# x2 of the later blocks in on-chip tiles instead of scratch memory, and a five-row U ring throughout, in a hybrid encoder layer

## The chip, the cores and the metric

The kernel runs on one core of a Trainium2 chip. The metric is the device time of one execution in microseconds (us), the median of several. The core has TensorE (PE), VectorE (DVE), ScalarE (ACT), GpSimd (POOL) and SyncE (SP), and 16 DMA engines that move data between memory off the chip and the on-chip memory; SyncE and ScalarE issue plain transfers, GpSimd the gathers by index.

## The reference

One encoder layer in float32 for 256 and 1024 tokens of width 1024, with shared weights. The two sequences are 10 blocks of 128 tokens.

```python
x = x + mixer(x, ...)            # input projection, RG-LRU group and convolution group, W_out
x = x + mem_cross_attn(x, ...)   # 4 heads over 256 memory tokens; the result is called x2 here
x = x + peer(x, ...)             # below
return rmsnorm(x, g_final)

def peer(x, ...):                # T tokens, 8 heads, 16 picks a head: 128 picks a token
    h = rmsnorm(x, g_peer)
    s = scores of h @ w_pq against 2 x 128 sub keys per head
    sv, si = top_k(s, 16)        # on both halves, then the 16 best of 16 x 16 sums
    eidx, gate = ...             # which of 16384 experts, softmax of the scores
    ub, vb = u_tab[eidx], v_tab[eidx]           # 128 rows of 1024 per token, twice
    act = gelu(einsum('td,tkd->tk', h, ub)) * gate
    return einsum('tk,tkd->td', act, vb)
```

## The kernel before

The first part (about 1750 us) computes the mixer for both sequences, products of weights that all blocks share, and the attention and routing of the first blocks. Then comes a steady part, one window for each block b from 3 on, and in it four strands run side by side on different engines:

- GpSimd issues the gathers, four U rows of block b and four V rows of block b-1 in turn (`gather_u` L642, issue L653; `gather_v`, issue L671). A gather fetches one row of 1024 floats for each of the 128 partitions, 0.524 MB. A block has 128 U gathers (one per pick) and 128 V gathers (one per token). U gathers go round a ring of rows (`u_slot`, `U_SLOT` L79): in blocks 0 to 2 it has five rows (`RU`), from block 3 on seven (`RU_WIDE`), the two more being the tiles H[0] and H[1]. Before gather n GpSimd waits for the dot that last used that row (`dot_ready`). The first gather of block 3 also waits until the mixer is done with H (`n == WIDE_U`). V gathers go in groups of four rows, two groups in turn (six in the last block).
- VectorE forms one dot product for each U row (`pick`, L1347): 128 in a block. Between the dots, at places given in turns of six dots by the table `STEADY` (21.3 turns a block), it does its part of the attention and routing of block b+1: `add_attention` at turn 9.5, and in each of four quarters, two turns apart from 12.5 on, `top16` (from L1367), `cand_top` and `experts`, with three, three and six dots between them. Its order is written out by hand; a wait of one item holds back all that stand behind it.
- TensorE accumulates the V rows of block b-1 with its weights (L1975) and does the products of the attention and routing of block b+1.
- ScalarE does the exponentials, norms and copies; SyncE issues the plain transfers in the order of its own list.

x2 of a block is needed twice: at once, for the norm ahead of routing (`front_norm`), and two windows later, in `final_add`, where the PEER result is added. `add_attention(b)` (L1493) leaves x2 in the tile XC. XC is then wanted by `top16`, which keeps its scores and indices there. So SyncE stores x2 to scratch memory (`store_x2` L489), `top16` waits for that store, and `load_x2` (L493) brings it back into the tile E2, for `final_add(b)` (L1538), `final_gain(b)` and `store_y(b)`, after the y of the block before has been stored from E2. In window b SyncE's list is: load x1 of block b+1, load g_final, store y of block b-2, load x2 of block b-1, store x2 of block b+1; each is 0.524 MB.

The parts that the change touches:

Of the kernel before, what the change touches and what calls it, by code (L numbers as in the profile page):

```python
# [9 lines left out]
NB = T // P  # L10
# [9 lines left out]
PICKS = PH * TOPK  # L20
# [33 lines left out]
W_JOBS = [(i, q) for i in range(W_ITEMS) for q in range(4)]  # L54
ITEMS = (Z_ITEMS + len(B_ITEMS) + W_ITEMS, Z_ITEMS + len(B_ITEMS))

RU, RU_WIDE = 5, 7
RV, RV_WIDE = 8, 24
VG, VG_WIDE = RV // 4, RV_WIDE // 4
ZN = 4  # L60
# [13 lines left out]
              slice6=(11.2, 11.7, 12, 13.1), mix=(3.4, 10, 11, 12.9, 14, 15, 16), q=(18, 19, 20, 21))  # L74


WIDE_U = 3 * PICKS
WIDE_V = (NB - 1) * TT
U_SLOT = [n % RU for n in range(WIDE_U)] + [(5, 6, 4, 0, 1, 2, 3)[n % RU_WIDE] for n in range((NB - 3) * PICKS)]  # L79
V_SLOT = [n % VG for n in range(WIDE_V)] + [(2, 3, 4, 5, 0, 1)[n % VG_WIDE] for n in range(TT)]  # L80


# [92 lines left out]
def build(nc, a):  # L175
# [11 lines left out]
    with ctx:  # L187
# [3 lines left out]
        def sem(name):  # L191
            return ctx.enter_context(nc.semaphore(name))
# [40 lines left out]
        qk = QK.rearrange("p (k n) -> p k n", k=KD)  # L233
        vo = VO.rearrange("p (k n) -> p k n", k=KD)
        wp = [w.rearrange("p (k n) -> p k n", k=KD) for w in (WPA, WPB)]
        u_slot += H
        v_slot += [cut(WP_AT + r * D, D) for r in range(RV_WIDE - RV)]
        XC, AC, BC = (cut(SET_AT + i * D, D) for i in range(3))
        first = Attention(XC, AC, BC, bank(4, 2), bank(6, 2))
# [90 lines left out]
            return (bank(6) if b else ACC)[:, 0:P]  # L330

        def x2_tile(b):
            return H[0] if b == 0 else E2

        def g_final(b):
            return BC
# [72 lines left out]
        t3_done, h_ready, h_placed, s_done, s_read, ex_in, ex_out = (sem(n) for n in  # L409
            ("t3_done", "h_ready", "h_placed", "s_done", "s_read", "ex_in", "ex_out"))  # L410
        idx_ready, idx_turned, idxt_ready = (sem(n) for n in ("idx_ready", "idx_turned", "idxt_ready"))
        u_load = [sem(f"u_load{r}") for r in range(RU_WIDE)]
        v_load = [sem(f"v_load{r}") for r in range(VG_WIDE)]
        dot_ready, gelu_ready, a_ready, a_turned, at_ready = (sem(n) for n in
            ("dot_ready", "gelu_ready", "a_ready", "a_turned", "at_ready"))
# [8 lines left out]
        def _(sp):  # L424
# [185 lines left out]
            for b in range(3, NB):  # L610
                if b + 1 < NB:
                    load_x1(b + 1)
                sp.wait_ge(s_done, Q * (b + 1))
                load_final(b - 2)
                store_y(b - 2)
                load_x2(b - 1)
                if b + 1 < NB:
                    store_x2(b + 1)
            load_final(NB - 2)
            store_y(NB - 2)  # L620
            load_x2(NB - 1)
            store_y(NB - 1)
            sp.wait_ge(y_store, 16 * NB)

# [1 line left out]
        @block.gpsimd  # L626
        def _(g):
            g.memset(ident[:, :], 0.0).then_inc(pool_held, 1)
            g.memset(ones512[:, :], 1.0 / (CH * P)).then_inc(ident_ready, 1)
            g.iota(iota[:, :], pattern=[[1, TOPK]], base=0, channel_multiplier=0,  # L630
                   allow_small_or_imprecise_dtypes=True).then_inc(ident_ready, 1)
            g.wait_ge(pool_held, 1)
            g.affine_select(out=ident[:, :], in_=ident[:, :], compare_op=ALU.not_equal, fill=1.0,
                            base=0, pattern=[[-1, P]], channel_multiplier=1).then_inc(ident_ready, 1)
            for c in range(CH):
                g.memset(m0.XP[c][:, 0:A4], 0.0)
                g.memset(m0.XP[c][:, A4 + m0.T:A4 + m0.T + 1], 0.0)
                g.memset(m0.CI[c][:, 0:A31], 0.0)
                g.memset(m0.CI[c][:, A31 + m0.T:], 0.0).then_inc(m0.pads_ready, 1)
            g.memset(ZB, 0.0).then_inc(z_zero, 1)  # L640

            def gather_u(b, k):  # L642

                n = b * PICKS + k
                if k % QP == 0:
                    g.wait_ge(idx_ready, Q * b + k // QP + 1)
                if n >= RU and former(U_SLOT, n) is not None:
                    g.wait_ge(dot_ready, former(U_SLOT, n) + 1)
                if n == WIDE_U:
                    for half in range(2):  # L650
                        g.wait_ge(m1.x1_store[0][half], 16 * (m1.nb // 2 - 1))
                    g.wait_ge(m1.out_done, 4 * m1.nb)
                g.indirect_dma_start(out=u_slot[U_SLOT[n]], out_offset=None, in_=a["u"],  # L653
                                     in_offset=bass.IndirectOffsetOnAxis(ap=IDX[b % 2][:, k:k + 1], axis=0))\
                 .then_inc(u_load[U_SLOT[n]], 16)

            def gather_v(b, tt):

                group = b * TT + tt
                if tt == 0:  # L660
                    g.wait_ge(idxt_ready, b + 1)
                if group == 0:
                    g.wait_ge(s_done, 2 * Q)
                    g.wait_ge(x2_store, 32)
                if former(V_SLOT, group) is not None:
                    g.wait_ge(v_used, former(V_SLOT, group) + 1)
                if group == WIDE_V:
                    g.wait_ge(s_done, Q * NB)
                for quad in range(GROUP):
                    tok = quad * 32 + tt  # L670
                    g.indirect_dma_start(out=v_slot[V_SLOT[group] * GROUP + quad], out_offset=None, in_=a["v"],  # L671
                                         in_offset=bass.IndirectOffsetOnAxis(ap=IDXT[b % 3][:, tok:tok + 1], axis=0))\
                     .then_inc(v_load[V_SLOT[group]], 16)

            for k in range(PICKS):
                gather_u(0, k)
            for tt in range(TT):
                for quad in range(GROUP):
                    gather_u(1, tt * GROUP + quad)
                gather_v(0, tt)  # L680
            for b in range(2, NB):
                for tt in range(TT):
                    for quad in range(GROUP):
                        gather_u(b, tt * GROUP + quad)
                    gather_v(b - 1, tt)
            for tt in range(TT):
                gather_v(NB - 1, tt)
# [3 lines left out]
        def _(act):  # L691
# [208 lines left out]
                            conv_roots(1)  # L900
                    take_b(m, n)

            def front_norm(tiles, b, ssq, rsq, normed):

                act.activation(tiles.AC, tiles.XC, ACT.Square, accum_out=ms)
                act.drain()
                act.activation(rs, ms, ACT.Sqrt, scale=1.0 / D, bias=eps).then_inc(ssq, 1)
                act.wait_ge(rsq, b + 1)
                act.activation(tiles.AC, tiles.XC, ACT.Copy, scale=rs).then_inc(normed, 1)  # L909

            def norm1(b):
                if b < 2:
# [4 lines left out]
                    act.wait_ge(m1.out_took, 4)  # L917
                else:
                    act.wait_ge(x1_load, 16 * (b - 2))
                front_norm(tiles_of(b), b, ss1, rs1, xa_norm)  # L920

            def softmax(b):
                tiles = tiles_of(b)
# [11 lines left out]

            def norm2(b):
                act.wait_ge(x2_ready, b + 1)
                front_norm(tiles_of(b), b, ss2, rs2, xp_norm)

            def keep_h(b):  # L940
                act.wait_ge(t3_done, b + 1)
# [159 lines left out]
        def _(v):  # L1101
# [257 lines left out]
            def top16(b, q):  # L1359

                v.wait_ge(s_done, Q * b + (q + 1))
                if q == 0:
                    v.wait_ge(x2_store, 16 * (b + 1))
                src = score_bank(b, q)
                sets = [(4 * q + j, src[:, j * NK:(j + 1) * NK], AC[:, j * NK:(j + 1) * NK]) for j in range(4)]
# [127 lines left out]
            def add_attention(b):  # L1493
                tiles = tiles_of(b)
                v.wait_ge(xo_done, b + 1)
                v.tensor_tensor(tiles.XC, tiles.XC, tiles.scored, ALU.add).then_inc(x2_ready, 1)

            def norm2(b):
                v.wait_ge(ss2, b + 1)
# [38 lines left out]
            def final_add(b):  # L1538

                v.wait_ge(v_used, (b + 1) * TT)  # L1540
                v.wait_ge(x2t_load, 16 * (b + 1))
                v.tensor_tensor(x2_tile(b), x2_tile(b), ACC, ALU.add).then_inc(y_added, 1)  # L1542

            def final_gain(b):
# [766 lines left out]
```

## Time and profile before

| | us |
|---|---|
| median of 3 runs | 4229.27 |
| lowest and highest | 4224.05, 4232.81 |
| the profiled execution | 4228.06 |
| its span, first to last instruction | 4225.6 |

| engine | busy us | share of the span |
|---|---|---|
| PE | 2445.7 | 58% |
| DVE | 2655.0 | 63% |
| ACT | 584.2 | 14% |
| POOL | 2507.6 | 59% |

| DMA | |
|---|---|
| moved in all | 1500.15 MB |
| by the gathers' queue | 1342.34 MB |
| by SyncE's queue | 147.45 MB |

The profile is of one execution. Busy shares are means over stages with different limits, so they don't tell what sets the end; the slices, the waits of one block and the timeline do. A busy GpSimd is one that writes the descriptors of a gather: the transfer itself comes after. The landing of a gather is the time from its issue until all its parts have arrived.

### The profile page before, as it was taken

How to read it: one execution, taken by the hardware profiler on the slowest of the kernel's cores; microseconds unless marked ns; L12 is line 12 of the kernel's file. 1: busy time of each engine (PE TensorE's matmuls, PEld its weight loads, DVE VectorE, ACT ScalarE, POOL GpSimd, SP SyncE). 2: the span in 40 equal slices, each digit the busy share in tenths (PEclk: the TensorE clock that was granted, in tenths of full speed). 3: DMA queues.
4: the chain of work that ended last, by engine and by line, in shares of the span. 5: the costliest groups of instructions: out<-in, count | busy, mean ns of one | idle time of the engine just before them, and what ended most of it. 6: DMA issues, size and time to landing. Idle time of an engine off the chain costs nothing.

```text
span 4225.6 us, 30994 instructions
## 1 busy us (share of the span) xinstructions
PE 2445.7 (58%) x9556; PEld 988.2 (23%) x9556; DVE 2655.0 (63%) x6022; ACT 584.2 (14%) x1197; POOL 2507.6 (59%) x2585
## 2 busy tenths in 40 slices
PE   8998686977743776355355455345445445433345
PEld 6754332354211332021011011011112111100001
DVE  3516697775688854858757756856955955955420
ACT  6222403422101310010000000010010000000000
POOL 0001456743435654677777777777777777777775
PEclk9998797979876797677576578667667767765667
DMA  5325678988977998899999999999999999999998
GB/s 184 136 78 200 235 245 300 370 318 331 362 276 259 361 349 328 337 420 419 419 420 419 417 420 416 412 419 417 412 418 418 409 419 419 412 407 420 420 420 362
DMA packets 408484, 1500.15 MB, mean 355 GB/s; under 512 B 44800, under 2 KB 49280, under 8 KB 400768
## 3 DMA queue, kind: packets, MB, share of 16 engines
q0 software_dynamic: 368640, 1342.34, 80.0%
q1 hardware_dynamic: 33024, 147.45, 9.2%
q10 hardware_dynamic: 6656, 8.39, 0.5%
q8 instruction: 76, 1.25, 0.1%
q14 instruction: 88, 0.72, 0.0%
HBM read 1467.07 MB, written 30.93 MB: 355 GB/s over the span
## 4 chain that ended last, share of the span: by engine, by line
POOL 28%; DMA 22%; DVE 18%; PE 16%; issue 12%; ACT 2%; DVEq 1%; POOLq 0%; ACTq 0%; SPq 0%
POOL arena L671 16%; POOL arena L653 12%; DMA arena<-in_u,IDX 12%; DMA arena<-in_v,IDXT 8%; DVE arena L1347 7%; PE ps L1975 3%; PE ps L2010 3%; PE ps L1958 2%; PE ps L1837 2%; PE ps L1815 2%; DVE arena L1239 2%; DMA vo_scratch<-arena 1%; PE ps L1844 1%; DVE arena L1414 1%; DVE arena L1411 1%
## 5 line engine op out<-in xcount | busy, mean ns | idle before, releaser
L653 POOL DMA_INDIRECT arena<-in_u,IDX x1280 | 1272.2, 994 | 1135.5 <-DVE arena L1347 464.3
L1347 DVE SCALAR_TENSOR_TENSOR arena<-arena,ps 128x1024 f32<-128x1024 f32 x1152 | 1382.0, 1218 | 804.5 <-DMA arena<-in_u,IDX 793.4
L1975 PE MATMUL ps<-arena,ZB 128*32 128x512 f32 x5120 | 976.8, 903 | 1394.7 <-DMA arena<-in_v,IDXT 1379.2
L671 POOL DMA_INDIRECT arena<-in_v,IDXT x1280 | 1233.0, 963 | 557.5 <-issue 377.3
L1975 PEld LDWEIGHTS ps<-arena,ZB 128*32 128x32 f32 x5120 | 194.3, 142 | 2078.2 <-issue 2073.8
L2010 PE MATMUL ps<-arena 128*128 128x512 f32 x1216 | 556.7, 613 | 3.5 <-ACT arena L934 2.2
L987 ACT ACTIVATE ZB<-ACTT 128x4 f32<-128x4 f32 x320 | 62.9, 207 | 2002.1 <-PE ps L1975 1998.8
L2010 PEld LDWEIGHTS ps<-arena 128*128 128x128 f32 x1216 | 234.5, 198 | 346.8 <-issue 340.7
L1815 PE MATMUL ps<-arena 128*128 128x512 f32 (+1 forms) x768 | 285.7, 532 | 8.3 <-ACT arena L765 6.1
L1239 DVE SCALAR_TENSOR_TENSOR arena<-arena,cols 128x256 f32<-128x256 f32 (+3 forms) x480 | 244.5, 546 | 5.1
L1815 PEld LDWEIGHTS ps<-arena 128*128 128x128 f32 x768 | 147.3, 194 | 147.1 <-issue 138.1
L1958 PE MATMUL ps<-arena 128*128 128x512 f32 x320 | 154.4, 641 | 38.6 <-DVE arena L1333 35.4
L1347 DVE SCALAR_TENSOR_TENSOR arena<-arena 128x1024 f32<-128x1024 f32 x128 | 152.1, 1221 | 28.9 <-DMA arena<-in_u,IDX 28.1
L1542 DVE TENSOR_TENSOR arena<-arena,ps 128x1024 f32<-128x1024 f32 x10 | 12.2, 1217 | 163.0 <-PE ps L1975 163.0
L1837 PE MATMUL ps<-arena 128*128 128x256 f32 x512 | 112.4, 380 | 3.3 <-DMA arena<-in_items 2.2
L1837 PEld LDWEIGHTS ps<-arena 128*128 128x128 f32 x512 | 96.6, 190 | 19.7 <-issue 3.3
L1958 PEld LDWEIGHTS ps<-arena 128*128 128x128 f32 x320 | 64.5, 206 | 130.2 <-issue 89.8
L1347 DVE DVE_READ_ACCUMULATOR arena<-arena,ps 128x1 f32 x1152 | 94.6, 82 | 0.0
L2004 PE MATMUL ps<-ident,arena 128*128 128x128 f32 x320 | 58.9, 344 | 55.3 <-ACT arena L909 21.8
L1850 PE MATMUL ps<-arena 128*128 128x512 f32 x128 | 62.5, 632 | 23.8 <-ACT arena L810 9.4
L1844 PE MATMUL ps<-arena 128*128 128x256 f32 x256 | 63.4, 406 | 18.3 <-ACT arena L815 16.3
L1333 DVE SCALAR_TENSOR_TENSOR arena<-ps,small,arena 128x512 f32<-128x512 f32 x40 | 30.0, 749 | 68.9 <-PE ps L1958 68.7
(184 smaller groups left out, 1936.8 us busy)
## 6 DMA issues: line engine op xcount, KB each, us to landing
arena<-in_items SPq DMA_DIRECT2D x56, 1024.0 KB, 5.9
arena<-in_u,IDX POOLq DMA_INDIRECT x1280, 11.9
arena<-in_v,IDXT POOLq DMA_INDIRECT x1280, 10.1
arena<-in_w_out SPq DMA_DIRECT2D x20, 512.0 KB, 7.5
arena<-x_scratch SPq DMA_DIRECT2D x17, 512.0 KB, 6.5
wp_scratch<-arena SPq DMA_DIRECT2D x2, 4096.0 KB, 18.1
arena<-wp_scratch SPq DMA_DIRECT2D x16, 512.0 KB, 7.3
arena<-wp_scratch SPq DMA_DIRECT2D x2, 4096.0 KB, 31.2
```

What stands on the lines that cost most here:

```text
L653: g.indirect_dma_start(out=u_slot[U_SLOT[n]], out_offset=None, in_=a["u"], in_offset=bass.IndirectOffsetOnAxis(ap=IDX[b % 2][:, k:k + 1], ...
L671: g.indirect_dma_start(out=v_slot[V_SLOT[group] * GROUP + quad], out_offset=None, in_=a["v"], in_offset=bass.IndirectOffsetOnAxis(ap=IDXT[ ...
L987: act.activation(z[:, :, 31], turned[:, :, tt], ACT.Copy).then_inc(z_ready, 1)
L1239: return v.scalar_tensor_tensor(y, x, w, y, ALU.mult, ALU.add)
L1347: v.scalar_tensor_tensor(out=u, in0=u, scalar=1.0, in1=h_at(b), op0=ALU.mult, op1=ALU.mult, accum_out=DOT[b % 2][:, k:k + 1])\
L1815: ins = t.matmul(dst[:, 0:size], w[:, k * P:(k + 1) * P], m.HT[:, k, lo:lo + size], start=k == 0, stop=k == KD - 1)
L1837: ins = t.matmul(o[:, half * NMEM:(half + 1) * NMEM], w[:, half * D + k * P:half * D + (k + 1) * P], m.MT[k // 4][:, k % 4, :], start=k == ...
L1844: ins = t.matmul(o[:, half * NMEM:(half + 1) * NMEM], w[:, j * D + dq * P:j * D + (dq + 1) * P], kv[:, 2 * i + j, :], start=j == 0, stop=j ...
L1850: ins = t.matmul(o, kv[:, 2 * i + j, mem:mem + P], w[:, j * D + (q % 2) * BANK:j * D + (q % 2 + 1) * BANK], start=j == 0, stop=j == 1)
L1958: ins = t.matmul(m.out_bank(b, half), lhs, m.WO[grp * CH + c][:, half * BANK:(half + 1) * BANK], start=c == 0, stop=c == CH - 1)
L1975: ins = t.matmul(ACC[32 * quad:32 * quad + 32, half * BANK:(half + 1) * BANK], ZB[:, z + quad * ZW:z + quad * ZW + 32], v_slot[V_SLOT[n] * ...
L2010: ins = t.matmul(dst, lhs[:, k * P:(k + 1) * P], w[k][:, half * BANK:(half + 1) * BANK], start=k == 0, stop=k == KD - 1)
```

## The change

From block 4 on (`KEPT`) `add_attention(b)` writes x2 not to XC but to one of three tiles in turn, H[0], H[1] and E2, and there it stays: the norm reads it from there, `final_add`, `final_gain` and `store_y` use it in place. The stores and loads of x2 for blocks 4 to 9 go, and so do `top16`'s wait for the store and the wait of `final_add` for the load. Before it writes a tile `add_attention(b)` waits until the y of block b-3, which was in that tile, is stored; at block 4 it also waits until the mixer is done with H. H[0] and H[1] are no longer rows of the U ring, which has five rows in all blocks. Blocks 0 to 3 keep their store and load.

```diff
-RU, RU_WIDE = 5, 7
+RU, KEPT = 5, 4
-WIDE_U = 3 * PICKS
-U_SLOT = [n % RU for n in range(WIDE_U)] + [(5, 6, 4, 0, 1, 2, 3)[n % RU_WIDE] for n in range((NB - 3) * PICKS)]
+U_SLOT = [n % RU for n in range(NB * PICKS)]
...
-        u_slot += H
...
         def x2_tile(b):
-            return H[0] if b == 0 else E2
+            return H[0] if b == 0 else E2 if b < KEPT else (H[0], H[1], E2)[(b - KEPT) % 3]
+
+        def attended_tile(b):
+            return x2_tile(b) if b >= KEPT else tiles_of(b).XC
...
                 load_final(b - 2)
                 store_y(b - 2)
-                load_x2(b - 1)
-                if b + 1 < NB:
-                    store_x2(b + 1)
+                if b - 1 < KEPT:
+                    load_x2(b - 1)
             load_final(NB - 2)
             store_y(NB - 2)
-            load_x2(NB - 1)
...
-                if n == WIDE_U:
-                    for half in range(2):
-                        g.wait_ge(m1.x1_store[0][half], 16 * (m1.nb // 2 - 1))
-                    g.wait_ge(m1.out_done, 4 * m1.nb)
...
                 v.wait_ge(s_done, Q * b + (q + 1))
-                if q == 0:
+                if q == 0 and b < KEPT:
                     v.wait_ge(x2_store, 16 * (b + 1))
...
                 v.wait_ge(xo_done, b + 1)
-                v.tensor_tensor(tiles.XC, tiles.XC, tiles.scored, ALU.add).then_inc(x2_ready, 1)
+                if b >= KEPT:
+                    v.wait_ge(y_store, 16 * (b - 2))
+                if b == KEPT:
+                    for half in range(2):
+                        v.wait_ge(m1.x1_store[0][half], 16 * (m1.nb // 2 - 1))
+                    v.wait_ge(m1.out_done, 4 * m1.nb)
+                v.tensor_tensor(attended_tile(b), tiles.XC, tiles.scored, ALU.add).then_inc(x2_ready, 1)
...
                 v.wait_ge(v_used, (b + 1) * TT)
-                v.wait_ge(x2t_load, 16 * (b + 1))
+                v.wait_ge(x2t_load, 16 * min(b + 1, KEPT))
```

`front_norm` on ScalarE takes the tile to read as an argument, XC for the norm ahead of the attention and `attended_tile(b)` for the one ahead of routing.

## Rows read from the trace of the kernel before

**Rows 1.** The page, the span in 40 slices: GB/s that the DMA engines moved.
```profile
GB/s 184 136 78 200 235 245 300 370 318 331 362 276 259 361 349 328 337 420 419 419 420 419 417 420 416 412 419 417 412 418 418 409 419 419 412 407 420 420 420 362
```
**Rows 2.** The page, costliest groups: count, busy us, mean ns, idle before, releaser.
```profile
L653 POOL DMA_INDIRECT arena<-in_u,IDX x1280 | 1272.2, 994 | 1135.5 <-DVE arena L1347 464.3
...
L671 POOL DMA_INDIRECT arena<-in_v,IDXT x1280 | 1233.0, 963 | 557.5 <-issue 377.3
```
**Rows 3.** Windows: us; PE, PEld, DVE, ACT, POOL busy (x); PEclk, DMA share, GB/s.
```profile
2397.00:2727.00 330.00, 164.19 (x674) 49.07 (x674) 223.13 (x525) 22.84 (x60) 242.88 (x257) 0.73 1.02 416
...
3717.00:4035.00 318.00, 114.63 (x514) 22.10 (x514) 157.33 (x259) 12.58 (x41) 235.81 (x251) 0.61 1.02 418
...
2598.70:2715.40 116.70, 53.30 (x220) 14.52 (x218) 108.79 (x339) 4.98 (x13) 86.90 (x92) 0.76 1.02 411
```
**Rows 4.** Timeline of POOL, a calm stretch: start us, us, instruction, [idle before, releaser].
```profile
2520.83 0.94 POOL L671 DMA_INDIRECT arena<-in_v,IDXT  x1 [0.30 <-issue]
```
**Rows 5.** Waits in block 5 (2397 to 2727): us in total, times, longest us.
```profile
DVE arena L1347 <- DMA arena<-in_u,IDX: 84.0, 24, 7.2
...
POOL arena L653 <- DVE arena L1347: 12.3, 16, 2.7
...
DVE IDXT L1536 <- PE ps L2000: 7.4, 1, 7.4
```
**Rows 6.** DMA in block 5: queue's packets, MB, share; issues with median us to landing.
```profile
q1 hardware_dynamic: 720, 2.62, 1.9%
...
arena<-in_u,IDX POOLq DMA_INDIRECT x129, 11.9
...
x_scratch<-arena SPq DMA_DIRECT2D x1, 512.0 KB, 6.7
```
**Rows 7.** DMA from 1640 to 1757 us, the same gather on five rows.
```profile
arena<-in_u,IDX POOLq DMA_INDIRECT x30, 6.4
```
**Rows 8.** Timeline of SP in block 5: y store, x2 load, x2 store.
```profile
2437.16 0.34 SPq L504 DMA_DIRECT2D out<-arena  x1
2443.70 0.32 SPq L497 DMA_DIRECT2D arena<-x_scratch  x1
2556.28 0.32 SPq L491 DMA_DIRECT2D x_scratch<-arena  x1
```
**Rows 9.** Timeline of DVE in the routing part: top16, dots, cand_top, experts, next top16.
```profile
2598.69 0.89 DVE L1367 MAX8 arena<-ps 128x8 f32<-128x128 f32 x4
...
2603.97 1.20 DVE L1347 SCALAR_TENSOR_TENSOR arena<-arena,ps 128x1024 f32<-128x1024 f32 x1
...
2608.54 0.76 DVE L1385 TENSOR_TENSOR arena<-arena 128x256 f32<-128x256 f32 x2
...
2613.76 1.20 DVE L1347 SCALAR_TENSOR_TENSOR arena<-arena,ps 128x1024 f32<-128x1024 f32 x1
...
2617.34 0.20 DVE L1426 CAST arena<-SI 128x64 f32<-128x64 uint32 x1
...
2623.06 1.21 DVE L1347 SCALAR_TENSOR_TENSOR arena<-arena,ps 128x1024 f32<-128x1024 f32 x1
...
2629.91 0.89 DVE L1367 MAX8 arena<-ps 128x8 f32<-128x128 f32 x4
```
**Rows 10.** Timeline: first U gather of block 3; add_attention(4).
```profile
1740.59 0.94 POOL L653 DMA_INDIRECT arena<-in_u,IDX  x1 [0.30 <-issue]
...
1896.51 1.21 DVE L1496 TENSOR_TENSOR arena<-arena,ps 128x1024 f32<-128x1024 f32 x1
```
**Rows 11.** Timeline in block 2, five rows: first dot, freed gather, sixth dot.
```profile
1683.42 1.21 DVE L1347 SCALAR_TENSOR_TENSOR arena<-arena,ps 128x1024 f32<-128x1024 f32 x1
1684.91 0.94 POOL L653 DMA_INDIRECT arena<-in_u,IDX  x1 [11.81 <-DVE arena L1347]
1689.13 1.22 DVE L1347 SCALAR_TENSOR_TENSOR arena<-arena,ps 128x1024 f32<-128x1024 f32 x1
```
**Rows 12.** Waits in the routing part of block 5's window (2598.7 to 2715.4).
```profile
DVE arena L1347 <- DMA arena<-in_u,IDX: 1.7, 3, 0.8
```

More of the change, by code:

```diff
@@ L411, in build @@
         idx_ready, idx_turned, idxt_ready = (sem(n) for n in ("idx_ready", "idx_turned", "idxt_ready"))
-        u_load = [sem(f"u_load{r}") for r in range(RU_WIDE)]
+        u_load = [sem(f"u_load{r}") for r in range(RU)]
         v_load = [sem(f"v_load{r}") for r in range(VG_WIDE)]
@@ L901, in mixer_tail, with front_norm @@
                     take_b(m, n)
-            def front_norm(tiles, b, ssq, rsq, normed):
-                act.activation(tiles.AC, tiles.XC, ACT.Square, accum_out=ms)
+            def front_norm(tiles, x, b, ssq, rsq, normed):
+                act.activation(tiles.AC, x, ACT.Square, accum_out=ms)
                 act.drain()
@@ L908, in front_norm @@
                 act.wait_ge(rsq, b + 1)
-                act.activation(tiles.AC, tiles.XC, ACT.Copy, scale=rs).then_inc(normed, 1)
+                act.activation(tiles.AC, x, ACT.Copy, scale=rs).then_inc(normed, 1)
             def norm1(b):
@@ L919, in norm1 @@
                     act.wait_ge(x1_load, 16 * (b - 2))
-                front_norm(tiles_of(b), b, ss1, rs1, xa_norm)
+                front_norm(tiles_of(b), tiles_of(b).XC, b, ss1, rs1, xa_norm)
             def softmax(b):
@@ L937, in norm2 @@
                 act.wait_ge(x2_ready, b + 1)
-                front_norm(tiles_of(b), b, ss2, rs2, xp_norm)
+                front_norm(tiles_of(b), attended_tile(b), b, ss2, rs2, xp_norm)
             def keep_h(b):
```

## The prediction

> **What bounds the kernel now.** I read the page's slices first, then the costliest groups, then one block of the steady part through the views of windows, DMA and waits, and last the timeline where the work on VectorE is densest. All sums stand against the profiled execution: 4228.06 us, span 4225.6, which is 1.2 us under the median of the runs (4229.27).
>
> In the slices [rows 1] the reader should see where the flat part begins: from the eighteenth slice on the DMA engines move 407 to 420 GB/s, up to the last slice. The groups [rows 2] say what fills them: 1280 gathers of U rows (POOL) and 1280 of V rows, 0.524 MB each. The windows are cut from the first U gather of one block to that of the next [rows 3]: block 5, with routing beside it, takes 330 us, block 9, with none, 318. GpSimd issues a gather every 1.24 us when nothing holds it [rows 4], so 256 gathers are 318 us, and that is 422 GB/s, what the DMA engines also reach at best. So two limits lie on each other: the issuing engine and the DMA engines.
>
> Which of them sets the 330 us? In a block GpSimd waits 12.3 us for dots (16 times), and 318 + 12.3 is 330 [rows 5]. The dots in turn wait for landings, 84 us in 24 times. A U gather lands 11.9 us after its issue [rows 6]; in the more lightly loaded stretch before the flat part it was 6.4 [rows 7]. The 5.5 us between them are backlog in the gathers' queue. So GpSimd runs ahead of the DMA engines until the seven-row ring stops it: the DMA engines bound the block, and the ring only decides how much backlog they have. The other DMA work in a block is five transfers by SyncE, 1.9% of 330 us, so 6.3 us or 1.25 us each [rows 6]; 318 + 6.3 is 324, and the missing 6 us I can't assign to a queue. The Trainium skill, DMA: Bandwidth & Descriptors (Latency and other measured facts), holds two of the 16 DMA engines to be usually slower with gathers issued by GpSimd; since a gather counts as landed only with its last part, that would be a place for those 6 us, and the sum below doesn't use it.
>
> **What it removes.** Six stores (blocks 4 to 9) and six loads of x2: 12 transfers of 0.524 MB. At 1.25 us each, while the backlog never ends, that is 15.0 us less DMA work, and all of it would come off the end. They don't lie in a gap: SyncE issues the store at add_attention and the load 6 us after store_y [rows 8], both in a block that moves 416 GB/s in the mean [rows 3]. If instead GpSimd's issue rate were the bound, they would be worth nothing; these are the two ends, 0 and 15, and I take 15, since the backlog is there.
>
> Waits that go: top16 no longer waits for the store of x2. The store left 42 us before top16 starts (2556.3 against 2598.7, [rows 8, 9]), against 6.7 for such a transfer [rows 6], so nothing is gained. final_add loses its wait for the load, issued a whole block before its use: nothing. SyncE has fewer waits ahead of load_x1 and load_final, but those still go by the end of the block before: nothing.
>
> **What it adds.** add_attention(b) waits on VectorE for the y of block b-3, and behind it stand the dots. That y is stored at 2437.2, and the store of x2, which follows the add at once, at 2556.3, 119 us later [rows 8]: covered, until a y store takes over 100 us. The wait for the end of the mixer (out_done, x1_store) moves from GpSimd to add_attention(4). In the kernel before the first U gather of block 3 goes out behind that wait at 1740.6, and add_attention(4) is at 1896.5 [rows 10]: 156 us of cover. The add writes another tile with the same shape: nothing on VectorE.
>
> **The ring.** Blocks 3 to 9 go from seven U rows to five. Gather n then needs dot n-5. The order on GpSimd is four U, four V, so of a group the first three rows come up again after 9 gathers, 11.2 us, instead of 13.7 us at best with seven. A dot takes 1.22 us and GpSimd follows its end by 0.28 [rows 11]. So landing may take at most 11.2 - 1.5 = 9.7 us before GpSimd is held, where it now takes 11.9. In the calm part of a block (no routing) that costs only backlog: 9.7 is still over 3 us above the 6.4 of an idle queue, the DMA engines stay fed.
>
> In the routing part it is otherwise. The view of windows shows VectorE busy 108.8 of 116.7 us there [rows 3]. Two turns are 12 dots and three bursts: six dots, top16 (2598.69 to 2603.97, 5.3 us), three dots, cand_top (5.3), three dots, experts (5.8) [rows 9]; with 1.14 us from dot to dot 30.2 us, while 24 gathers take 29.8. Top16 to top16 is 31.2 us in this first pair [rows 9]; the part as a whole, 3.75 such pairs in 116.7 us [rows 3], gives 31.1, of which 0.5 is what GpSimd waits anyhow, so I take 30.6 as what the DMA engines allow now. Stepping five rows through it, with L from issue to landing: at the first of the six dots five rows can have landed, the sixth is issued at 1.22 + 0.28 us and can be used at 1.5 + L. Five dots are over after 5.7. The rest of the two turns then follows at VectorE's pace: 1.14 + 5.3 + 3.4 + 5.3 + 3.4 + 5.9. Together 26 + L. (The second row behind top16 and the last one ahead of experts come out at the same time, since each stands behind four V gathers.)
>
> What is L? At 11.9 the two turns would take 38 us, but then the DMA engines are faster than the issue, and the backlog drains within the first pair of turns, at no cost to them. After that L lies between 4.2 (a gather issued at 1684.91 was used by the dot of 1689.13, on five rows, [rows 11]) and the 6.4 of [rows 7]. At 4.2 two turns take 30.2, nothing lost. At 6.4 they take 32.4, 1.8 us lost. I take the middle, 5.3: 31.3, 0.7 lost. Three such pairs a block are 2 us; and as the next block then begins with no backlog, I add 1 us for the dots that wait at its start for the index transpose (VectorE waits 7.4 us for TensorE there now, [rows 5]). 3 us a block, six blocks with routing (4 to 9): 18 us. Bounds: 0 (L 4.2, covered start) and 6 x (1.8 x 4 + 1) = 49 us (L 6.4, four pairs).
>
> **Sum:** 4228.1 - 15 + 18 = 4231, with the 1.2 us to the median 4232.
>
> The Trainium skill, DMA: Bandwidth & Descriptors (Anatomy of one DMA, SWDGE path), gives 2.0 us and bytes over 436 GB/s for one such DMA, an estimate of 3.2 us here. By it L would be under 4.2, five rows would do without any loss, and the time would be that of the first rival; no row here shows a gather that fast.
>
> **Rivals.**
> First, five rows are enough: L is near 4.5 once the backlog is gone, as SyncE's load is lighter too, and the routing pairs stay at 30.2 to 30.6. Then only the saving is left, with at most a few us of loss: 4214 to 4220. For it speaks the row of 4.2 us; against it, that this one gather came after a pause of 12 us and had empty queues ahead of it. Chance 0.26.
>
> Second, the ring costs more than the transfers: L settles at 6.4 or above, since GpSimd still issues at nearly the rate the DMA engines can carry, and each pair of turns loses 1.8 us and more, four pairs a block, six blocks: 43 to 49 us, less 15: 4255 to 4263. It is slower by over 0.2% from L 5.8 on with three pairs (1.2 x 3 + 1 = 4.6 a block, 28 in all). For it: the 6.4 is from slices that move only 328 to 337 GB/s [rows 1]. Chance 0.30. Within it a small part (0.02): the 11.9 us isn't backlog but a delay that stays. Then nine issues take 13.4 us instead of 11.2, four groups of eight gathers (three such steps and one of five issues) 46.4 us instead of 39.7, and seven blocks of 32 groups lose about 370 us. Against that speaks the 6.4 on the same queue.
>
> Third, the transfers were hidden: GpSimd's 1.24 us is the real bound, and its 12.3 us of waits come from bursts on VectorE, not from backlog. Then 0 is saved; five rows move the waits around for 0 to 18 us: 4229 to 4247. For it: 422 GB/s is as much what GpSimd can issue as what the DMA engines can take. Against: the landing time of 11.9. Chance 0.12, half of it within 0.2%.
>
> **How the numbers follow.** Forecast (loss and saving near each other, 4221 to 4238) 0.32, first rival 0.26, second 0.30, third 0.12. A measurement of this kernel can tell 0.2%, 8.5 us, from no change, so faster is below 4220.8 and slower above 4237.7. Faster: the first rival, 0.26. Within: 0.32 + 0.06 + a little of the second's lower edge = 0.40. Slower: 0.34. The forecast alone has 4221 to 4238; the range for 8 in 10 takes in most of the first and the second: 4214 to 4260.
>
> **What would show it.** Landing of U gathers down from 11.9 to 9.7 or less in calm parts, and to 5 to 6.5 in routing. GpSimd's waits for dots up from 12.3 us a block in 16 times to more waits, most of them in the routing part, at the sixth dot of the run of six; VectorE's waits for U landings in the routing part, 1.7 us in 3 times now [rows 12], up to several us, just ahead of the sixth dot. Top16 to top16 at 31.3 us in the second to fourth quarter. SyncE's transfers three a block instead of five. Block 9, with no routing, 1 us shorter. Blocks still at 329 to 331 us. It is wrong if blocks with routing take 327.5 us (no loss by the ring), or 335 and more (L above 6), or if VectorE waits in add_attention.

## The result

| | us |
|---|---|
| changed kernel, median (lowest, highest) | 4277.12 (4272.82, 4280.47) |
| kernel before, on the same chips | 4226.66 (4215.98, 4232.81) |
| ratio, 95% interval | 1.0124 [1.0103, 1.0145] |
| profiled execution of the changed kernel, its span | 4277.7 |

The change makes the kernel 50 us slower. The forecast was 4232, the range ended at 4260.

First the slices of the changed kernel, GB/s, against [rows 1]:

```profile
GB/s 188 133 84 187 257 250 302 373 323 324 356 239 308 356 335 307 349 418 391 399 419 390 395 416 399 382 419 406 385 420 415 380 416 417 383 410 420 419 420 383
```

The flat part is flat no more: of the 22 slices from the eighteenth to the last but one, nine have 380 to 399. The windows, cut from the first U gather of a block to that of the next (columns as in [rows 3]; block 3, block 5, block 9, and the routing part inside the window of block 5):

```profile
1741.00:2090.00 349.00, 164.95 (x674) 49.20 (x674) 237.81 (x572) 22.85 (x60) 244.13 (x257) 0.69 0.98 392
2428.00:2768.00 340.00, 164.64 (x674) 48.54 (x674) 224.34 (x526) 22.84 (x60) 243.40 (x256) 0.72 1.01 400
3779.00:4093.00 314.00, 112.11 (x498) 21.46 (x498) 155.73 (x257) 12.57 (x41) 236.48 (x252) 0.60 1.03 420
2626.00:2749.40 123.40, 54.29 (x219) 15.06 (x217) 109.91 (x340) 4.98 (x13) 85.52 (x90) 0.72 0.99 381
```

Block 5 takes 340 us instead of 330, and its routing part 123.4 instead of 116.7 [rows 3], with the DMA engines at 381 GB/s in it where they had 411. Block 9, without routing, takes 314 instead of 318; its window ends at the last U gather of all and holds 251 gathers, where that of another block holds 256. Block 3 is the worst, 349; before it began at the same time and took this row:

```profile
1741.00:2067.00 326.00, 162.05 (x658) 49.23 (x658) 231.94 (x564) 22.85 (x60) 242.64 (x256) 0.70 1.02 416
```

By the first U gathers of all blocks, block 3 lost 22.1 us, blocks 4 to 8 together 39.1 (1650.1 to 1689.2), block 9 gained 4.5, and the stretch after the last U gather 5.1 (190.3 to 185.2). That is 51.6 of the 52.1 us between the two spans.

The waits and the DMA view of block 5 in the changed kernel (us in total, times, longest; then packets, MB, share, and the median us to landing; against [rows 5, 6]):

```profile
DVE arena L1342 <- DMA arena<-in_u,IDX: 93.0, 32, 5.7
...
POOL arena L648 <- DVE arena L1342: 26.0, 25, 3.9
```

```profile
q1 hardware_dynamic: 432, 1.57, 1.1%
...
arena<-in_v,IDXT POOLq DMA_INDIRECT x128, 6.2
```

SyncE's queue moves three transfers instead of five, as it should. A gather lands in 6.2 us, where it took 11.9: most of the backlog is gone. (The view has the 6.2 at the V gathers; by the records of the semaphores the U gathers have 6.5 over the block and 6.2 in its routing part, against 12.0 before.) GpSimd waits 26 us for dots instead of 12.3. Nothing waits in add_attention.

The timeline of GpSimd in the routing part shows where it waits (start, duration, [idle before, releaser]). "Row 80" is the U row of dot 80 of the block, both counted from 0. The four lines of L648 up to 2641.57 are rows 80 to 83, then come four V gathers and rows 84 and 85:

```profile
2635.18 0.94 POOL L648 DMA_INDIRECT arena<-in_u,IDX  x1 [0.30 <-issue]
2636.43 0.94 POOL L648 DMA_INDIRECT arena<-in_u,IDX  x1 [0.30 <-issue]
2637.67 0.94 POOL L648 DMA_INDIRECT arena<-in_u,IDX  x1 [0.31 <-issue]
2641.57 0.93 POOL L648 DMA_INDIRECT arena<-in_u,IDX  x1 [2.97 <-DVE arena L1342]
2642.81 0.93 POOL L666 DMA_INDIRECT arena<-in_v,IDXT  x1 [0.30 <-issue]
2644.05 0.94 POOL L666 DMA_INDIRECT arena<-in_v,IDXT  x1 [0.30 <-issue]
2645.29 1.44 POOL L666 DMA_INDIRECT arena<-in_v,IDXT  x1 [0.31 <-issue]
2647.04 1.22 POOL L666 DMA_INDIRECT arena<-in_v,IDXT  x1 [0.30 <-issue]
2648.56 0.94 POOL L648 DMA_INDIRECT arena<-in_u,IDX  x1 [0.30 <-issue]
2649.80 0.94 POOL L648 DMA_INDIRECT arena<-in_u,IDX  x1 [0.31 <-issue]
```

And VectorE's run of six dots, rows 81 to 86; these are the first four:

```profile
2649.40 1.21 DVE L1342 SCALAR_TENSOR_TENSOR arena<-arena,ps 128x1024 f32<-128x1024 f32 x1
...
2650.54 1.22 DVE L1342 SCALAR_TENSOR_TENSOR arena<-arena,ps 128x1024 f32<-128x1024 f32 x1
...
2651.68 1.22 DVE L1342 SCALAR_TENSOR_TENSOR arena<-arena,ps 128x1024 f32<-128x1024 f32 x1
...
2654.54 1.22 DVE L1342 SCALAR_TENSOR_TENSOR arena<-arena,ps 128x1024 f32<-128x1024 f32 x1 [1.64 <-DMA arena<-in_u,IDX]
```

Gather 83 needs dot 78, and dot 78 stands behind cand_top (top16, cand_top and experts are called bursts below: stretches of VectorE without a dot). So GpSimd stands still for 2.97 us with four V gathers behind it; these follow, and only then row 84. It is issued at 2648.56, VectorE wants it 4.3 us later, at 2652.9, and gets it 1.64 us after that. VectorE has little spare time in this part (109.9 us busy of 123.4), so that is lost, once in each two turns: in the mean of the six blocks dot 84 waits 1.3 us, dot 96 1.3, dot 108 1.2 and dot 120 1.1, by the records of dots and gathers. It is the fourth dot of the run that waits most; the sixth, dot 86, waits 0.4.

### The profile page after: what moved, and what is told of

Its sections match the earlier page's. It is cut to its first block, busy times and chain, and to the rows that moved or that the text cites. A ratio compares the mean times of both kernels' runs of the same rounds, so it can differ in the third digit from the quotient of the medians.

```text
span 4277.7 us, 30976 instructions
## 1 busy us (share of the span) xinstructions
PE 2440.2 (57%) x9556; PEld 986.0 (23%) x9556; DVE 2662.3 (62%) x6022; ACT 584.7 (14%) x1197; POOL 2514.2 (59%) x2585
## 4 chain that ended last, share of the span: by engine, by line
POOL 27%; DVE 23%; DMA 19%; PE 15%; issue 12%; ACT 3%; DVEq 1%; ACTq 0%; POOLq 0%; SPq 0%
POOL arena L666 16%; DMA arena<-in_u,IDX 14%; POOL arena L648 12%; DVE arena L1342 10%; PE ps L2011 3%; PE ps L1959 2%; PE ps L1838 2%; DMA arena<-in_v,IDXT 2%; PE ps L1976 2%; PE ps L1816 2%; DVE arena L1234 2%; DMA vo_scratch<-arena 1%; DVE arena L1409 1%; PE ps L1845 1%; DVE arena L1406 1%
## 5 line engine op out<-in xcount | busy, mean ns | idle before, releaser
L648 POOL DMA_INDIRECT arena<-in_u,IDX x1280 | 1279.9, 1000 | 1195.7 <-DVE arena L1342 550.0
L2005 PE MATMUL ps<-ident,arena 128*128 128x128 f32 x320 | 54.5, 326 | 56.6 <-ACT arena L904 22.1
```

## The experiments

Each is the kernel before or the changed kernel with the edit that is named. The second time is that of the kernel before on the same chips, and where a gain or loss is given with its interval it goes by the ratio.

**Five rows alone.** In the kernel before: `U_SLOT = [n % RU for n in range(NB * PICKS)]`, nothing else.

> The kernel before with one edit: the U ring has five rows in all blocks, x2 is still stored and loaded. Theory A (the ring of five costs what was measured, about 65 us, and the removed transfers give back up to 15): 4277 to 4292, routing parts of 122 to 124 us instead of 116, block 3 about 20 us longer than before. Theory B (the loss is in the new tile, the new wait on VectorE or the changed list of SyncE): near 4228, routing parts of 116 us.

4287.33 us against 4226.15, ratio 1.0149 [1.0132, 1.0166]. Block 5:

```profile
2424.00:2763.00 339.00, 164.52 (x674) 49.53 (x674) 224.94 (x526) 22.86 (x60) 243.27 (x256) 0.70 1.01 404
```

The ring alone costs 61 us (interval 56 to 70), so theory B, which puts the loss elsewhere, falls. Against this kernel the changed one is 10 us faster, but that is about as much as the two intervals leave open; in the two traces, from the first U gather of block 3 to the end, it is 7.7 us.

**The transfers alone.** In the kernel before, seven rows, x2 of blocks 4 to 9 neither stored nor loaded: it leaves out their x2, so its result isn't the reference's. The cut shows SyncE's list; `top16` also loses its wait for the store, and `final_add` waits for the y store of the block before instead of the load:

```diff
-                load_x2(b - 1)
-                if b + 1 < NB:
-                    store_x2(b + 1)
+                if b - 1 < 4:
+                    load_x2(b - 1)
...
-            load_x2(NB - 1)
```

> The kernel before with seven rows, but x2 of blocks 4 to 9 is neither stored nor loaded (left out: those blocks add the PEER result to what stands in E2, so their result isn't the reference's; final_add waits for the y store ahead of it instead). It prices the 12 transfers alone. If the DMA queue's backlog sets a block, 15 us less: 4211 to 4215, GpSimd's waits for dots in a block down from 12.3 to 9 or 10 us. If GpSimd's issue rate sets it, no change: 4226 to 4230.

4207.33 us against 4226.15, ratio 0.9959 [0.9949, 0.9969]: 17 us by the ratio, of which the interval leaves 13 to 22. Block 5 and GpSimd's waits in it:

```profile
2390.00:2717.00 327.00, 169.34 (x674) 50.35 (x674) 223.80 (x525) 22.84 (x60) 243.14 (x257) 0.66 1.02 417
```

```profile
POOL arena L651 <- DVE arena L1345: 7.2, 10, 2.4
```

By the first U gathers blocks 4 to 8, which lose nine transfers, take 1638.9 us instead of 1650.1: 1.25 us for each. So with seven rows the DMA queue sets the block, and the transfers were on the path.

**Four, four, four.** The changed kernel with equal runs of dots between the bursts:

```diff
-              top=(12.5, 14.5, 16.5, 18.5), cand=(13, 15, 17, 19), expert=(13.5, 15.5, 17.5, 19.5))
+              top=(12.5, 14.5, 16.5, 18.5), cand=(13.17, 15.17, 17.17, 19.17), expert=(13.84, 15.84, 17.84, 19.84))
```

> The changed kernel with one edit: in the routing part four dots stand between the bursts (4, 4, 4) instead of 3, 3, 6, so that no run of dots needs a sixth row. Theory A (two turns take 26 us and a landing because the sixth dot of the run waits for a gather issued behind the first): two turns fall from 32.5 to 30.5 to 31.5 us, six blocks gain 3.75 pairs of 1 to 2 us each: 4235 to 4255. Theory C (the number of rows counts, whatever the run's length, since the burst itself lets the queue run dry): 4270 to 4280, two turns stay at 32 to 33 us.

4218.84 us against 4226.15, ratio 0.9984 [0.9974, 0.9993]: 58 us less than the changed kernel, and more than theory A expected; theory C, for which only the number of rows counts, falls. Block 3, block 5, its routing part:

```profile
1743.00:2081.00 338.00, 165.66 (x674) 49.06 (x674) 237.77 (x572) 22.86 (x60) 243.51 (x257) 0.70 1.00 405
2408.00:2736.00 328.00, 166.94 (x674) 50.00 (x674) 222.85 (x525) 22.85 (x60) 243.16 (x256) 0.69 1.02 414
2606.10:2723.40 117.30, 54.96 (x224) 15.51 (x226) 111.12 (x343) 4.98 (x13) 89.24 (x93) 0.70 1.03 419
```

Block 5 is where seven rows without transfers are, 327 to 328 us, and blocks 4 to 8 together take 1638.2 us, against 1638.9 there. So neither five rows nor the new tiles, the wait for y and SyncE's new list cost anything in these blocks, if the bursts stand in the right places. Block 3 still takes 338.

**The same in the kernel before**, as a control.

> The kernel before with the same edit of the routing part (4, 4, 4), seven rows and x2 stored. With seven rows no run needs a row that isn't there, the DMA queue sets the block: no change, 4224 to 4232. If it is faster by more than 0.2%, the 0.5 to 1 us of waits that each pair of turns has in the kernel before came from the run of six too.

4224.35 against 4226.15, ratio 0.9998 [0.9989, 1.0008]: nothing, as expected.

**Six rows, x2 stored.** `RU, RU_WIDE = 5, 6` in the kernel before, with the order of rows `(5, 4, 0, 1, 2, 3)`.

> The kernel before with six rows instead of seven from block 3 on, x2 stored. If what costs is the sixth dot of a run of six (theory A), six rows lose nearly nothing in routing (pairs of 30.5 to 31 us) and a few us at the start of block 3: 4228 to 4238. If each row counts alike (theory C: five rows cost 61 us, so six cost 30): 4250 to 4262, pairs of 31.7 us.

4237.80 against 4226.85, ratio 1.0029 [1.0019, 1.004]. 12 us for one row, where five rows cost 61: the second row taken away costs four times the first. That fits neither theory well: with six rows the routing parts lose too (4 to 5 us a block), where a run of six needs no seventh row.

**Seven rows from block 4 on**, five in block 3 (`WIDE_U = 4 * PICKS` in the kernel before, the rows in the order `(5, 6, 2, 3, 4, 0, 1)`).

> The kernel before with the seven rows from block 4 on, five in block 3. Block 3 got 22 us longer with five rows in the whole kernel; of it some 10 us stand in its routing part and 11 in front of it, by the 16 us of routing that end block 2. If that is block 3's own and nothing makes it good: 4243 to 4250, block 3 at 348 us, the others at 330. If a longer block 3 is made good later: 4228 to 4238.

4244.19 against 4226.85, ratio 1.0044 [1.0027, 1.0061]. By the first U gathers block 3 takes 348.0 us, block 4 324.3, the others 329 to 331: block 3's 22 us are its own, and 6 of them come back in block 4, where the backlog builds up again.

**Three, four, five.** The changed kernel with `expert=(13.67, 15.67, 17.67, 19.67)`: the longest run has as many dots as the ring has rows.

> The changed kernel with runs of 3, 4 and 5 dots between the bursts, so that the longest is as long as the ring. If only a run longer than the ring costs (theory A as written, the sixth dot): as 4, 4, 4, that is 4217 to 4225, pairs of 30.5 us. If a run costs as soon as its gathers must all land within the burst ahead of it, in proportion to its length: half way, 4240 to 4250, pairs of 31.5 us.

4277.38 against 4226.85, ratio 1.0119 [1.0102, 1.0136]: as the changed kernel to the microsecond. This took theory A down. The waits of its routing part (2625.2 to 2748.4), and below them those of the changed kernel (2626 to 2749.4), are much alike:

```profile
POOL arena L648 <- DVE arena L1342: 10.6, 7, 3.0
DVE arena L1342 <- DMA arena<-in_u,IDX: 5.4, 9, 1.2
```

```profile
POOL arena L648 <- DVE arena L1342: 13.5, 9, 3.0
...
DVE arena L1342 <- DMA arena<-in_u,IDX: 7.2, 6, 2.0
```

The new one, theory D, came from the timeline shown above: what counts is which of its group of four the held gather is. Behind a burst that follows dot r the gather r+6 is held (its row is freed by dot r+1). If r+6 is the first of its four, the V gathers of the group before are out already and fill the time of the burst. If it is the second, they are out as well. If it is the last, four V gathers and the next U row wait with it; if it is the third, the fourth waits with it, and these behind both. Theory E is the other reading of the runs so far: unequal runs cost, equal ones don't.

| bursts behind dots (mod 4) | runs | run of |
|---|---|---|
| 2, 1, 0 | 3, 3, 6 | the change |
| 2, 2, 2 | 4, 4, 4 | first |
| 2, 1, 1 | 3, 4, 5 | above |
| 2, 3, 3 | 5, 4, 3 | next |
| 0, 0, 0 | 4, 4, 4 | two dots later |
| 3, 3, 3 | 4, 4, 4 | one dot later |

**Five, four, three.** `cand=(13.34, 15.34, 17.34, 19.34), expert=(14, 16, 18, 20)`.

> The changed kernel with runs of 5, 4 and 3 dots behind top16, cand_top and experts: the lengths of the run that gave 4277 (3, 4, 5) in the opposite order. Theory D, formed on the runs so far: with five rows gather r+6 is held through a burst behind dot r; if it is the first of its four (r = 2 mod 4) or row r+5 is (r = 3), the V gathers of the group ahead went out during the burst and cost nothing, but if it is the third or last of its four (r = 0 or 1), it stands ahead of four V gathers, 5 us, and the next U rows come late. Bursts here stand behind rows 2, 3 and 3 (mod 4), in the run with 3, 4, 5 behind 2, 1 and 1. Theory D: 4215 to 4225, pairs of 30.5 us, no held gather. Theory E (unequal runs cost, equal ones don't): 4265 to 4280.

4219.25 against 4222.02, ratio 0.9992 [0.9982, 1.0001]. The same lengths in the opposite order, 58 us apart (54 by the two ratios). In the routing part (2593.1 to 2712) there are no waits of VectorE for U rows any more; GpSimd's waits are each as short as its own gap:

```profile
POOL arena L648 <- DVE arena L1342: 8.8, 29, 0.3
```

**Four, four, four, two dots later.** `top=(12.84, ...), cand=(13.5, ...), expert=(14.17, ...)`.

> The changed kernel with 4, 4, 4 as before, every burst two dots later: behind rows that are 0 mod 4. Theory D: the last of the four U rows or the one ahead of it is held for a dot behind the burst, 1 to 1.7 us are lost at each of 12 bursts, 12 to 20 us a block, six blocks: 4290 to 4340. Theory E (only equal runs count): 4215 to 4225.

4291.19 against 4222.02, ratio 1.0164 [1.0147, 1.0181]. The waits of its routing part, 2631 to 2758.1:

```profile
POOL arena L648 <- DVE arena L1342: 16.8, 17, 3.0
DVE arena L1342 <- DMA arena<-in_u,IDX: 14.1, 7, 5.0
```

72 us by a shift of two dots, at the lower edge of what was expected. The dots that wait in this kernel, 84, 92, 100 and so on, each use the first row of a group, the one behind four V gathers.

**Four, four, four, one dot later.** `top=(12.67, ...), cand=(13.34, ...), expert=(14, ...)`.

> The changed kernel with 4, 4, 4, every burst one dot later: behind rows that are 3 mod 4. Theory D: nothing is lost, 4215 to 4225. If the place of the burst matters in another way than D says (its distance from the scores of TensorE, say), this one moves too, by as much as the shift by two.

4219.49 against 4222.02, ratio 0.9996 [0.9987, 1.0006]: as without the shift. Theory D is shown: it named the places that lose and those that don't before the three runs. Theory E falls with the opposite order and with the shift by two; this shift it has as free too.

Theory D also has what the kernel with six rows loses. There the held gather is r+7, and behind experts (r = 80, 92, ..) that is the last of its four: in its trace gathers 87, 99, 111 and 123 are held, 1.1 to 3.4 us in the mean. With seven rows it is r+8, the first of the next four.

**U and V gathers in turn.** The changed kernel (3, 3, 6), in GpSimd's list from block 3 on:

```diff
                         gather_u(b, tt * GROUP + quad)
-                    gather_v(b - 1, tt)
+                        gather_v(b - 1, tt, range(quad, quad + 1))
```

> The changed kernel (3, 3, 6) with U and V gathers one by one in turn from block 3 on, instead of four and four. Then no U row stands behind four V gathers. Row 84, which now waits 1.2 us in each pair of turns, comes 3.7 us earlier. If the V gathers are the whole of the routing part's loss: pairs of 30.5 us, 4220 to 4235. If the run of six is a second limit behind it (the sixth dot at 26 us and a landing of 6.3): pairs stay at 32.3 us, the wait moves from row 84 to row 86, 4265 to 4280.

4240.17 against 4222.02, ratio 1.0044 [1.0027, 1.0061]. Between the two expectations: 37 us of the loss are gone (34 by the two ratios). From the records of the dots and gathers of all six routing parts, row 84 no longer waits and row 86, the sixth of the run, waits 1.0 us in each two turns, its gather being held 1.2. The waits of the routing part (2602.4 to 2720.9):

```profile
POOL arena L648 <- DVE arena L1345: 7.2, 6, 1.4
DVE arena L1345 <- DMA arena<-in_u,IDX: 4.6, 5, 1.2
```

So the run of six is a limit, but the second. With the gathers in turn it costs 1.0 us in two turns (31.3 us), not the 26 + 6.3 = 32.3 us that the prediction's formula gives.

**In turn, and four, four, four.**

> The changed kernel with both: U and V gathers one by one in turn, and 4, 4, 4 dots between the bursts. With the gathers in turn alone the pairs took 31.3 us and the only row that waited was 86, the sixth of the run. If that run is the second limit of the routing part: pairs of 30.3 to 30.5 us, routing excess down by 5 to 6 us a block, and the part ahead of routing keeps its 4 to 5 us of excess (7 to 8 with four and four): blocks of 325 us, 4203 to 4212. If the two don't add up: 4217 to 4222, as with either the better alone.

4212.37 against 4221.55, ratio 0.9969 [0.9959, 0.9979]. The waits at the sixth dot are gone, as expected, but the block isn't 325 us:

```profile
2405.00:2732.00 327.00, 167.78 (x674) 49.88 (x674) 222.67 (x526) 22.84 (x60) 243.51 (x256) 0.68 1.02 416
```

All kernels without x2 transfers that don't lose to the ring end at 327 to 328 us a block, whatever their ring and order. Over 1.24 us a gather GpSimd here loses 3 to 5 us ahead of the routing part and 5 to 6 in it (blocks 4 to 8), with four, four, four alone 7 to 8 and 2: what one part gave up came back in the other. That the DMA queue allows no less than 327 us is the likely reading, but no run shows it.

**Lent rows.** The changed kernel with four, four, four, and H[0] and H[1] as rows 6 and 7 of the ring for the first 44 gathers of block 3; add_attention(4) comes at dot 57.

> The changed kernel with 4, 4, 4 dots between the bursts, and H[0] and H[1] lent to the U ring for the first 44 gathers of block 3, until add_attention(4) wants them. The kernel with 4, 4, 4 alone lost 11.5 us against seven rows without x2 transfers, all of it in block 3 (337.8 us against 325). If that comes from the gathers held in the burst that ends block 2: block 3 at 326 to 329 us, 4207 to 4212. If it comes later in block 3: 4215 to 4221.

4212.25 against 4226.85, ratio 0.9961 [0.9947, 0.9975]. Block 3 takes 330 us:

```profile
1744.00:2074.00 330.00, 166.19 (x674) 49.78 (x674) 235.88 (x570) 22.84 (x60) 243.17 (x257) 0.68 1.02 414
```

The gather that is held there, in the changed kernel and in this one (start, duration, [idle before]):

```profile
1755.91 0.94 POOL L648 DMA_INDIRECT arena<-in_u,IDX  x1 [11.23 <-DVE arena L1342]
```

```profile
1758.98 0.93 POOL L655 DMA_INDIRECT arena<-in_u,IDX  x1 [3.89 <-DVE arena L1349]
```

Block 2 ends with a quarter of routing in one piece, 16 us without a dot. With five rows GpSimd gets three gathers into block 3 and stands for 11.2 us; with seven it gets nine gathers into it, five U and four V, and stands for 3.9.

**All three: in turn, four, four, four, lent rows.**

> The one before with H[0] and H[1] lent to the ring for the first 44 gathers of block 3 as well. Block 3 lost 11 to 12 us with five rows ahead of its routing, and 7 of them came back with the lent rows. If the same holds here: block 3 at 326 to 330 us and 4197 to 4206. If the order of the gathers has made it good already: as the one before.

4210.43 against 4221.55, ratio 0.9970 [0.9961, 0.998]. Block 3 takes 331.0 us by its first U gathers, 2.7 less than without the lent rows; the rest is as the one before. In time it can't be told from the two kernels ahead of it.

**In turn, in the kernel before.**

> The kernel before (seven rows, x2 stored, 3, 3, 6) with the gathers one by one in turn from block 3 on: a control for the two above. If with seven rows the backlog of the DMA queue sets the block, the order of the gathers is worth nothing: 4222 to 4230. If the order alone is what makes the two above fast: 4205 to 4215.

4225.51 against 4221.55, ratio 1.0009 [0.9999, 1.0019]: nothing, so the order of the gathers matters only where the ring is short.

The fastest of those that compute the whole layer are the changed kernel with four, four, four and either the lent rows, the gathers in turn or both: 0.3 to 0.4% under the kernel before.

## Why the prediction was wrong

What bounds the kernel, by the landing time against that of an idle queue: right. The kernel without transfers and seven rows shows it: blocks 5 to 8, with two transfers less each, are 2.5 us shorter in the mean. One reading under it was wrong: the 318 us of block 9 are not 256 gathers at GpSimd's 1.24 us but 251 at 1.27, so block 9 went at the DMA queue's pace too. At that pace 256 gathers take 324 us, with block 9's own transfers in it.

The saving, 15 us: right for seven rows (17, interval 13 to 22; 15.3 in the traces from the first U gather of block 3 on). Beside the short ring it is 10 in the medians and 7.7 in the traces; that it is less there because the ring sets part of each block is likely, but the two intervals don't exclude 15.

The waits that go, the new wait on VectorE, the moved wait for the mixer, the tiles, each at nothing: right. Five rows alone are slower than the whole change, and with the bursts moved blocks 4 to 8 are as short as without any of this.

The ring, 18 us: wrong, 61. The step that failed is the stepping of the two turns: "at the first of the six dots five rows can have landed". In the timeline above dot 81 starts at 2649.40, with row 84 issued 0.84 us before it and row 85 0.4 us after it: only rows 81 to 83 can have landed, since the gather that cand_top held, 83, has four V gathers between it and row 84. The prediction asked what a run of six dots needs and not what each burst holds on GpSimd. It has V gathers in an aside, for "the second row behind top16 and the last one ahead of experts" (rows 88 and 80, say); row 84, which waits most, is neither, and these wait 0.4 us or less. The runs show: 54 to 58 us from the place of the bursts alone, with the gathers in turn 37 us back, and the run of six as the second limit.

Beside it three terms of the sum were too small.

First, the landing time. I took 5.3 us, the middle between a gather with empty queues and the 6.4 of the stretch before. It is 6.2 in the routing part. The row of 6.4 was the nearer one. By the prediction's own formula this gives 32.2 us for two turns; the changed kernel has 31.7 to 34.4, and 123.4 us for the whole part. That the two are near is luck, since the formula follows row 86 and the time is lost at row 84. The Trainium skill, DMA: Bandwidth & Descriptors (Anatomy of one DMA, SWDGE path), gives 2.0 us and the bytes over 436 GB/s, an estimate of 3.2 us. The traces don't agree: the fastest gather of all, after a pause, took 4.0 us, and the medians of blocks 3 to 8 with five rows are 6.1 us and more.

Second, the number of pairs. The part has 3.75 of them and I counted three as costly, one as the drain of the backlog. But a block with five rows begins its routing with 6 to 7 us of landing time, so there is next to nothing to drain, and all of it costs. (The 9.7 us that the ring allows are reached in block 9, where no burst drains the queue.) By the formula: with 6.2, 1.6 us over 3.75 pairs and the 1 us at the start of the block are 7 us a block. GpSimd's excess over 1.24 us a gather in the routing part rose from 3.3 to 5.0 us to 11.6 to 13.8, 9 us a block.

Third, block 3: 22 us, where the sum had 3. Ten are its routing part. Between 7 and 8 are the dotless 16 us at the end of block 2: GpSimd stands 7.3 us longer there, and the lent rows give 7.8 us back. Such an edge lies in [rows 11] as the wait of 11.81 us on a ring of five; I read that row for its landing time and not for what it says of a block's edge. The last 4 to 5 are backlog that isn't built up. With seven rows the landing time rises from 6.4 to 12 us in block 3, and GpSimd gets as much ahead of the DMA engines; with the seven rows from block 4 on the same shows in block 4, 324.3 us instead of 329.9. The prediction counted six blocks with routing beside them and never asked what a shorter ring does at the edge to block 3.

The second rival (landing at 6.4 us) had the right sign and the right part of the block, at a chance of 0.30. It too follows the sixth dot, and it was short by block 3: it has 7 to 8 us for that block, and with the measured 22 it would have been 4269 to 4278. The first rival (five rows are enough, 4214 to 4220) is what blocks 4 to 8 do once the bursts are moved; the 4218.8 us of that kernel still hold the 12 to 13 us that block 3 loses.

Block 9 gained 4.5 us instead of 1, and the end 5. From the first U gather of block 9 to the end the kernel before takes 508.4 us, without the transfers 505.8, with five rows alone 501.3 and the changed kernel 498.7. So two transfers less are 2.5 us, and the short ring gives 7 us back there: the kernel before enters block 9 with a landing time of 11 us, the changed one with 6. The link between the two is argued; the 7 us are shown.

## What to carry to other kernels

Where one in-order queue feeds two rings, count for each wait what stands behind it: put a long stretch without consumption where the gather that it holds is the first of its group, or alternate the two rings. Of the 61 us that the two rows cost with the bad place, the place alone was worth 54 to 58; with a good one they cost nothing in blocks 4 to 8, and 12 to 13 us in block 3. A backlog in front of a transfer queue isn't waste: here it covered the consumer's bursts, and the ring that was cut to where the backlog ends made the consumer's schedule the bound. A ring's depth must also be checked at the edges, where another stage's longest stretch meets it.

## What the runs showed of the hardware

A gather's issue on GpSimd takes 0.94 us, but 1.44 and 1.22 in the timeline above, while VectorE picks the experts (2643.7 to 2649.4). Of the 63 issues over 1 us in the kernel before, from block 3 on, 56 overlap a TENSOR_TENSOR or TENSOR_REDUCE of VectorE, of the 1856 shorter ones 176. In the kernels before and after this adds 3 to 4 us a block, and it falls on the V gathers behind a held one when the bursts stand in the wrong place.

In the kernel before, the gathers' backlog is theirs alone: they land in 11.9 us, and SyncE's transfers of the same size in the same block in 6.7 [rows 6]. From block 5 on it is also mostly the lateness of one of the 16 parts in which a gather is reported landed. The records have 16 rises of the semaphore for a gather; in block 5 the fifteenth comes 6.5 us after the issue and the sixteenth 12.0, in blocks 5 to 8 6.3 to 7.3 and 11.8 to 12.0, with x2 transfers and without (medians of a block's U gathers). In block 3 the last is 0.1 us behind the one before it, in block 4 2.6. In block 5 of the changed kernel the two are 6.3 and 6.5. Whose part comes last, the records don't tell.

The kernels without x2 transfers and without a loss to the ring all end at 327 to 328 us a block, 256 gathers of 1.24 us and three transfers of 1.25 being 321.2; the other 6 us I can still not assign. The late part would be a place for them, but with five rows it is late by less than 1 us and the block is as long.
